# Order of VectorE and ScalarE work in the last group's step of a state-space layer, and 18 identity products left out

**Profile.** How to read it: one execution, slowest core, us unless ns; L and a number is a source line. 1 busy time by engine, 2 the same in 40 slices (tenths; PEclk the granted TensorE clock), 3 DMA queues, 4 the chain that set the end, 5 groups by cost and what they waited for, 6 DMA issues and landing times.

```text
span 1371.5 us, 25177 instructions
## 1 busy us (share of the span) xinstructions
PE 1308.7 (95%) x11074; PEld 739.2 (54%) x11074; DVE 483.0 (35%) x740; ACT 361.1 (26%) x508; POOL 37.7 (3%) x62
## 2 busy tenths in 40 slices
PE   8999999999999999999999999999988999987885
PEld 7778888888899987443334333344332343332231
DVE  7775555446689984320111210120110120110112
ACT  6764444335578863200000100000000000000101
POOL 1000000000002221000000000000000000000000
PEclk9999999999999999999999999999999999999998
DMA  9345555555665646999999999999999999999994
GB/s 332 99 160 193 182 194 185 185 187 172 170 176 153 240 159 257 404 424 426 425 428 424 425 426 425 426 427 424 426 426 426 424 426 426 425 427 426 425 427 168
DMA packets 86221, 445.11 MB, mean 325 GB/s; under 512 B 7472, under 2 KB 33344, under 8 KB 62432
## 3 DMA queue, kind: packets, MB, share of 16 engines
q1 hardware_dynamic: 80688, 432.04, 79.0%
q10 hardware_dynamic: 5088, 10.75, 2.2%
q0 software_dynamic: 336, 0.71, 0.2%
HBM read 442.43 MB, written 1.05 MB: 323 GB/s over the span
## 4 chain that ended last, share of the span: by engine, by line
PE 74%; DMA 20%; DVE 3%; ACT 1%; DVEq 1%; issue 1%; SPq 0%; ACTq 0%
PE bank L1358 24%; PE bank L1376 12%; DMA e_ring<-moe_w_gu_in 12%; PE bank L851 10%; PE bank L853 10%; PE bank L852 10%; DMA e_ring<-moe_w_down_in 7%; PE bank L1326 1%; PE bank L1345 1%; DVE w_lo L1489 1%; DMA ring<-swa_w_qkv_in 1%; DVE acc L1825 1%; PE bank L1216 1%; ACT w_hi L558 1%; PE bank L1074 0%
## 5 line engine op out<-in xcount | busy, mean ns | idle before, releaser
L1358 PE MATMUL bank<-e_ring,xgT 128*32 128x512 f32 (+1 forms) x4864 | 467.8, 541 | 22.4 <-DMA e_ring<-moe_w_gu_in 21.1
L1358 PEld LDWEIGHTS bank<-e_ring,xgT 128*32 128x32 f32 x4864 | 155.3, 110 | 334.2 <-issue 294.4
L1376 PE MATMUL bank<-e_ring,m_hT 128*32 128x512 f32 (+1 forms) x2464 | 234.8, 538 | 18.3 <-DMA e_ring<-moe_w_down_in 18.3
L1489 DVE TENSOR_TENSOR w_lo<-ring,w_hi 128x2048 fp32r<-128x2048 f32 (+1 forms) x84 | 191.8, 2287 | 108.8 <-ACT w_hi L558 108.6
L558 ACT ACTIVATE w_hi<-ring 128x2048 fp32r<-128x2048 f32 (+1 forms) x84 | 158.9, 1895 | 127.9 <-PE bank L853 120.1
L1376 PEld LDWEIGHTS bank<-e_ring,m_hT 128*32 128x32 f32 x2464 | 78.5, 110 | 169.1 <-issue 126.6
L851 PE MATMUL bank<-w_hi,hT_hi 128*128 128x512 f32 (+1 forms) x336 | 130.8, 389 | 2.3 <-DVE w_lo L1489 1.9
L852 PE MATMUL bank<-w_lo,hT_hi 128*128 128x512 f32 (+1 forms) x336 | 129.1, 384 | 0.0
L853 PE MATMUL bank<-w_hi,hT_lo 128*128 128x512 f32 (+1 forms) x336 | 129.1, 384 | 0.0
L2059 DVE TENSOR_TENSOR m_sg<-m_sg,bank 128x512 f32<-128x512 f32 (+1 forms) x38 | 22.3, 613 | 229.3 <-PE bank L1358 229.3
L2073 DVE COPY m_sg<-bank 32x512 f32<-32x512 f32 (+1 forms) x22 | 13.4, 609 | 239.2 <-PE bank L1376 238.9
(11 more groups left out here) (350 smaller groups left out, 1215.7 us busy)
## 6 DMA issues: line engine op xcount, KB each, us to landing
e_ring<-moe_w_gu_in SPq DMA_DIRECT2D x128, 1792.0 KB, 33.9
e_ring<-moe_w_down_in SPq DMA_DIRECT2D x55, 2048.0 KB, 35.5
ring<-ffn_w_gu_in SPq DMA_DIRECT2D x28, 1024.0 KB, 5.2
ring<-ffn_w_down_in SPq DMA_DIRECT2D x14, 1024.0 KB, 4.9
ring<-ssm_w_in_in SPq DMA_DIRECT2D x8, 1024.0 KB, 5.1
ring<-ssm_w_in_in SPq DMA_DIRECT2D x16, 512.0 KB, 3.9
ring<-ssm_w_in_in SPq DMA_DIRECT2D x32, 256.0 KB, 4.6
ring<-ssm_w_out_in ACTq DMA_DIRECT2D x8, 1024.0 KB, 5.0
```

The lines of the kernel that those rows point to most:

```text
L1358: ins = pe.matmul(hidden_bank(s, b)[quad_of(q)].rearrange("p (m v) -> p m v", v=STRIP), xgT[:, k, quad_of(b)], columns_of(e_slot(p * LAYER ...
L1376: ins = pe.matmul(bank[DOWN[b]][quad_of(q), 0:columns.stop - columns.start], m_hT[:, DOWN_ROWS * c + r, rows], wv[:, columns], start=(c == ...
L1489: dve.tensor_tensor(w_lo[:, m % RING, 0:w], ring[:, m % RING, 0:w], w_hi[:, m % SPLIT, 0:w].bitcast(F32), ALU.subtract).then_inc(lo_ready, 1)
```

**Timings so far.**

- time, median of 3: 1373.28 us (1373.19 to 1374.88)
- the profiled execution: time, span: 1373.21 us, 1371.5 us
- TensorE, VectorE, ScalarE, GpSimd busy: 1308.7, 483.0, 361.1, 37.7 us
- chain that ended last: TensorE, DMA, VectorE: 74%, 20%, 3%
- granted TensorE clock 490.38 to 496.30, 496.30 to 500.40 us: 1.00, 1.00
- granted TensorE clock 550 to 560, 560 to 570, 570 to 580 us: 1.00, 0.83, 1.00
- TensorE busy 540 to 550, 550 to 560, 560 to 570 us: 8.99, 8.79, 8.90 of 10 us

**Task.**

```python
def mamba2_ssd(h, w_in, conv_w, conv_b, dt_bias, a_log, d_skip, norm_g, w_out):
    zxbcdt = h @ w_in
    z, xbc, dt = jnp.split(zxbcdt, [SSM_D_INNER, SSM_D_INNER + SSM_CONV_DIM], axis=-1)
    xbc = jax.nn.silu(_causal_dwconv(xbc, conv_w, conv_b))      # 4 taps
    xs, bm, cm = jnp.split(xbc, [SSM_D_INNER, SSM_D_INNER + SSM_GROUPS * SSM_STATE], axis=-1)
...
    y = _ssd_scan(xs, dt, a, bm, cm)      # (C B^T * decay) @ (x dt), by groups
    y = y + xs * d_skip.reshape(SSM_GROUPS, rep)[..., None].astype(xs.dtype)
    y = y.reshape(bsz, seq, SSM_D_INNER)
    y = rmsnorm(y * jax.nn.silu(z), norm_g)
    return y @ w_out
```

**Patch.** In step s = G - 1 VectorE now gates group G - 3, weights and crosses the decays of group G - 2, and convolves group G - 1 after that; the call that makes the low parts up to the third chunk of w_out closes the step. On ScalarE the third exponential of group G - 2 and the high parts of Y of group G - 3 stand ahead of the Silus of group G - 1, and the high part of w_out's third chunk stands behind them. On TensorE the 18 identity products are gone, `cross_decay(G - 2)` comes before the first output product, and the third output product of tile 0 comes behind the Y products of group G - 2. In the other steps the order is that of before. The lines that the new functions of VectorE replace are left out here; their operations are the same.

```diff
@@ -721,6 +721,19 @@
                 if g + 1 < G:
                     act.activation(decay_stat[:, (g + 1) % 2], decay_of, ACT.Copy,
                                    scale=of_group[:, g + 1:g + 2]).then_inc(c_stat, 1)
+
+            def cross_exponentials(g):
+
+                act.wait_ge(c_abx, g + 1)
+                act.activation(arg[:, 2], bank[4][:].rearrange("p (r t) -> p r t", r=REP), ACT.Exp).then_inc(c_exp, 1)
+
+            def y_hi(g):
+
+                act.wait_ge(c_gated, g + 1)
+                for k in range(2):
+                    act.activation(yT_hi[:, 2 * g + k], yg_T[:, k], ACT.Copy,
+                                   scale=vT[:, 32 + 2 * g + k:33 + 2 * g + k]).then_inc(c_yThi, 1)
+
             for s in range(G + 2):
                 tiles = (2 * s, 2 * s + 1, KI + s, KI + G + s)
                 if s == G - 1:
@@ -740,9 +753,12 @@
                     if s == 0:
                         act.wait_ge(c_parts, 1)
                         act.activation(decay_stat[:, 0], decay_of, ACT.Copy, scale=of_group[:, 0:1]).then_inc(c_stat, 1)
-                    ahead(GR0 + 2 * s + (3 if s < G - 1 else 4))
+                    ahead(GR0 + 2 * s + 3)
                     if s >= 1:
                         decay_exponentials(s - 1)
+                    if s == G - 1:
+                        cross_exponentials(G - 2)
+                        y_hi(G - 3)
                     if s == 0:
                         ahead(GR0 + 4)
                     act.wait_ge(c_conv, s + 1)
@@ -757,16 +773,10 @@
                     ahead(SO0 + 2 * (s - G + 1))
                 if s == G:
                     decay_exponentials(G - 1)
-                g = s - 2
-                if g >= 0:
-                    act.wait_ge(c_gated, g + 1)
-                    for k in range(2):
-                        act.activation(yT_hi[:, 2 * g + k], yg_T[:, k], ACT.Copy,
-                                       scale=vT[:, 32 + 2 * g + k:33 + 2 * g + k]).then_inc(c_yThi, 1)
-                g = s - 1
-                if 0 <= g < G:
-                    act.wait_ge(c_abx, g + 1)
-                    act.activation(arg[:, 2], bank[4][:].rearrange("p (r t) -> p r t", r=REP), ACT.Exp).then_inc(c_exp, 1)
+                if s >= 2 and s != G - 1:
+                    y_hi(s - 2)
+                if 1 <= s <= G and s != G - 1:
+                    cross_exponentials(s - 1)
             ahead(MOE0 - 1)
             act.wait_ge(c_var, 1)
             act.activation(st[:, 4, 4:6], st[:, 4, 2:4], ACT.Sqrt).then_inc(c_sqrt, 1)
@@ -1195,14 +1205,10 @@
                             if i == 3 or (i == 1 and half == 1):
                                 ins.then_inc((c_proj, chunk_used)[i // 2], 1)
                 if s == G:
+                    cross_decay(G - 2)
                     pe.wait_ge(c_u, 2 * G)
-                    for c in range(3):
-                        if c == 2:
-                            pe.wait_ge(c_exp0, 2 * G - 2)
-                            turn(3, 18)
+                    for c in range(2):
                         out_product(c, (0,))
-                        if c == 0:
-                            cross_decay(G - 2)
                 g = s - 2
                 if g >= 0:
                     z_transposes(g)
@@ -1219,6 +1225,8 @@
                             ins = pe.matmul(o[:, P:T], Xdt[:, 1, r * 64:(r + 1) * 64], arg[:, 1, r],
                                             start=False, stop=True)
                     ins.then_inc(c_y, 1)
+                if s == G:
+                    out_product(2, (0,))
                 g = s - 1
                 if 0 <= g < G:
 
@@ -1815,64 +1823,88 @@
             ahead(GR0 + 3)
             decay_parts()
             dve.wait_ge(c_zs, 8)
+            def convolution(s):
+                dve.wait_ge(c_u, 2 * s + 2)
+                for tap in range(CONV - 1):
+                    for i, ct in enumerate((2 * s, 2 * s + 1, KI + s, KI + G + s)):
+                        ins = dve.scalar_tensor_tensor(acc[:, i], U[:, i, tap:tap + T], cwT[:, tap, ct:ct + 1],
+                                                       acc[:, i], ALU.mult, ALU.add)
+                    if tap < CONV - 2:
+                        dve.drain()
+                ins.then_inc(c_conv, 1)
+            def gated(g):
+                dve.wait_ge(c_y, g + 1)
+                if g >= 1:
+                    dve.wait_ge(c_sq, g)
+                for k in range(2):
+                    ins = dve.scalar_tensor_tensor(yg_T[:, k], XC[g % 3][:, k], skip[:, 2 * g + k:2 * g + k + 1],
+                                                   bank[6][:, k * T:(k + 1) * T], ALU.mult, ALU.add)
+                ins.then_inc(c_yadd, 1)
+                dve.drain()
+                dve.tensor_tensor(yg_T, yg_T, bank[7][:].rearrange("p (k n) -> p k n", k=2),
+                                  ALU.mult).then_inc(c_gated, 1)
+            def weighted(g):
+                hs = slice(g * REP, (g + 1) * REP)
+                dve.wait_ge(c_xT, g + 1)
+                if g >= 1:
+                    dve.wait_ge(c_y, g)
+                for t in range(TT):
+                    xt = bank[2][:, t * T:(t + 1) * T].rearrange("p (r c) -> p r c", r=REP)
+                    ins = dve.tensor_tensor(Xdt[:, t].rearrange("p (r c) -> p r c", r=REP), xt,
+                                            by_t[9][:, t, hs].unsqueeze(2).to_broadcast([P, REP, 64]), ALU.mult)
+                ins.then_inc(c_xd, 1)
+                dve.wait_ge(c_cb, g + 1)
+                cb = bank[5][:, 0:3 * P].rearrange("p (b c) -> p b c", b=3)
+                for b, of in ((0, 0), (1, 2)):
+                    dve.wait_ge(c_exp0, 2 * g + b + 1)
+                    dve.tensor_tensor(arg[:, b], arg[:, b], cb[:, of].unsqueeze(1).to_broadcast([P, REP, P]),
+                                      ALU.mult)
+            def y_lo(g):
+                dve.wait_ge(c_yThi, 2 * g + 2)
+                for k in range(2):
+                    dve.scalar_tensor_tensor(yT_lo[:, 2 * g + k], yg_T[:, k],
+                                             vT[:, 32 + 2 * g + k:33 + 2 * g + k],
+                                             yT_hi[:, 2 * g + k].bitcast(F32), ALU.mult,
+                                             ALU.subtract).then_inc(c_yTsb, 1)
+            def crossed(g):
+                dve.wait_ge(c_exp, g + 1)
+                cb = bank[5][:, P:2 * P].unsqueeze(1).to_broadcast([P, REP, P])
+                dve.tensor_tensor(arg[:, 2], arg[:, 2], cb, ALU.mult).then_inc(c_m, 1)
             for s in range(G + 2):
                 if s == G - 1:
                     ahead(SO0 + 1)
+                    gated(s - 2)
+                    weighted(s - 1)
+                    crossed(s - 1)
+                    convolution(s)
+                    dve.drain()
+                    y_lo(s - 2)
+                    ahead(GR0 + 2 * s + 4)
+                    continue
                 if s < G:
...
+                    convolution(s)
+                    ahead(GR0 + 2 * s + 3)
+                else:
                     ahead(SO0 + 2 * (s - G + 1))
...
+                if s >= 2:
+                    gated(s - 2)
+                if 1 <= s <= G:
+                    weighted(s - 1)
+                if s >= 2:
+                    y_lo(s - 2)
+                if 1 <= s <= G:
+                    crossed(s - 1)
                 if s < G:
                     ahead(GR0 + 2 * s + 4)
             ahead(MOE0 - 1)
```

More of the change, by code:

```diff
@@ L1820, in _ @@
                     ahead(SO0 + 1)
-                if s < G:
[L1822 to L1830, removed]
@@ L1831, in _ @@
-                if s >= G:
-                    ahead(SO0 + 2 * (s - G + 1))
[L1833 to L1875, removed]
+                    gated(s - 2)
[5 more added lines that the diff above has]
+                    ahead(GR0 + 2 * s + 4)
```

**Forecast.** TensorE was taken to bound the kernel where the change acts. A 7 us idle for 4.02 us removed made it 2.96 us late, plus 1.7 us of clock, together 4.7 us: 1378.0 us, range 1375.6 to 1380.2.

**Effect.** New time over old: 1.0034, so close to no change.

The changed kernel takes 1378.14 us (median of 8, 1377.15 to 1378.93) against 1373.24 us for the kernel before (median of 8). The ratio is 1.0034, with a 95% interval of 1.0025 to 1.0044: 4.9 us slower. The profiled execution took 1378.85 us, its span is 1377.1 us. The engines' busy times are nearly those of before (TensorE 1306.9 us, VectorE 483.2, ScalarE 361.1, GpSimd 37.7): the loss is waiting and slower matmuls, not work.

What follows compares the result with a forecast made beforehand.

Steps and rivals of the forecast that it cites:

- the decays would be early and the Y products would not wait: Group before last: decays ready at 494.3 us, before TensorE ends the second output product at 496.34; Y products end near 498.2.
- The sum of the chain through convolution, Silu, high part and low part: Ahead of tile 0's third output product: 494.26 + 5.15 + 1.71 + 1.96 + 2.13 = 505.21 us; TensorE idle from 498.2, 7 us.
- The net cost without the clock: Third output product of tile 0 ends at 507.97 us, against 505.01 for the last group's decays before: 2.96 us late.
- The clock: After TensorE's 7 us idle, granted clock may drop as before the experts (0.83 over 10 us): estimated loss 1.7 us.
- the delay reaches the end: Everything behind the third output product, expert weight loads included, waits on TensorE's progress, so the loss reaches the kernel's end.
- The strongest way to a time that is not slower: Expert phase hides the delay, its weight stream setting the end: about 1373.5 us; chances given: same 0.12, faster 0.07.
- GpSimd's squares: Now later, they may stretch the low part of w_out's third chunk by about one more us.
- The rival: From the follow-up experiments: leaving out the 18 identity products causes the loss, the new order being harmless; no chance given.

**Why the prediction was right.**

The changed kernel took 1378.14 us, 4.90 us more than the kernel before; 1378.0 us was forecast. The main cause, shown: the new order puts the third chunk of w_out behind the last group's convolution and Silus, so TensorE stands idle for 7.09 us ahead of the third output product of tile 0, and then runs most of that product at half clock. In the changed kernel the convolution starts at 494.43 us instead of 490.14, since the decays now come first on VectorE; the Silus follow it, the chunk's high part follows the Silus (501.23 us instead of 487.95), and the low part, without which the product may not start, ends at 505.45 us (503.16 + 2.29). With nothing changed but the high part's place, back ahead of the decay exponentials, the wait fell to 4.33 us and the time from 1378.14 to 1375.06 us.

Point by point:

- That the decays would be early and the Y products would not wait: right. The crossing product, forecast to be ready at 494.3 us, ended at 494.51, and TensorE did the Y products without a pause.
- The sum of the chain through convolution, Silu, high part and low part: forecast 505.21 us for the start of the third output product, measured 505.60, of which 0.27 us was there before the change acts. The idle stretch, forecast at 7.0 us, was 7.09. The terms were the durations of the same operations in the kernel before, set one behind another in the new order; none of them changed by more than 0.2 us.
- The net cost without the clock, the idle stretch less the identity products taken out: forecast 2.96 us. With the idle stretch filled with 30 identity products the clock stayed at 1.00, and the stretch between two fixed points (the z transposes ahead of everything that differs, and the last group's third decay product behind it) was 3.05 us longer than before; the time was 3.25 us up.
- The clock: forecast as an estimate of 1.7 us, from a dip to 0.83 over 10 us elsewhere in the trace. The third output product took 4.56 us instead of 2.85, so 1.71 us more, and the 30 identity products took 1.8 us out of the stretch and 1.7 us out of the time. That the clock would fall in the idle stretch was the mechanism, and it held; that the size fits so well is partly luck, since the price was carried over from a dip elsewhere, and behind other waits in this place it came to 1.6 and 2.4 us. The Trainium skill (TensorE: Matmul & The Clock Gate, "What's actually happening") names two clock levels, 1.2 and 2.4 GHz; the trace agrees, with a granted clock of 0.50 and 1.00, at which matmuls of 512 columns started 0.43 and 0.23 us apart.
- That the delay reaches the end: right. It was 4.83 us where the change acts, 5.10 us at the first expert matmul, 4.90 us in the time. The strongest way to a time that is not slower, that the expert phase would hide it, did not happen: in the program the weight loads of the experts wait for chunks that the output products use up, and the first load issued behind the change came at 521.30 us instead of 516.20, as late as TensorE's work.
- GpSimd's squares, which I feared would lengthen the low part by another microsecond, did not: the low part took 2.29 us, and GpSimd was done when it started.

The parts add up. Counted from start to start on TensorE, the identity products give back 3.93 us; the wait, from the start of the last Y products to that of the third output product, costs 7.16 us (7.48 instead of 0.32); the clock costs 1.71 us; and the last group's decays and transposes behind it take 2.38 us instead of 2.49. That is -3.93 + 7.16 + 1.71 - 0.11 = 4.83 us, as measured between the two fixed points.

The rival, that the loss comes from leaving out the identity products, falls: the kernel before without them, and otherwise unchanged, took 1371.61 us (ratio 0.9992, 0.9983 to 1.0001). There they had filled waits of 1.31 and 1.59 us, in which the clock held. In the new order 30 of them gave back 1.7 us of the 4.9, by keeping the clock up; the wait itself stayed.

The late chunk is not all that the new order costs. With both parts of the third chunk made ahead of the convolution the wait for it was gone, but the kernel took 1376.37 us, where I had forecast 1373.3: TensorE then waited 1.15 us for the Silus and 3.22 us for the last group's weighting, and the next product, nearly all of it at half clock, took 2.4 us longer. VectorE is full in this stretch (7.76 of 8 us from 490 to 498 us in the changed kernel), and there the low part, moved ahead, delayed the convolution, the Silus and the weighting, which TensorE needs as well. No kernel measured here with the new order beat the kernel before.

**What to carry to other kernels.**

When an order of work is changed, look for what stands behind the moved work in the same engine's queue: here a weight chunk's two parts, the high one 13 us later and the low one 8 us later than before. The durations of the operations of before, set end to end in the new order, engine by engine, up to the first wait of the engine that sets the end, gave the start of the third output product as 505.21 us, for 505.60 measured. They do not give the clock: with both parts of the chunk moved ahead of the convolution, the starts came out nearly right and the time was still 3 us above the forecast of 1373.3 us, 2.4 us of it by the clock. An idle stretch on TensorE can have a second price, paid by what runs after it (here 1.7 us behind 7.09); it shows in the granted clock of the stretch behind and in the pace of the matmuls there.

**What the runs showed of the hardware.**

- The clock's price did not grow with the wait. Behind the wait of 7.09 us the next product took 4.56 us instead of 2.85, 1.7 us longer; behind 4.33 us (only the high part moved back) 507.07 - 502.66 = 4.41 us, 1.6 us longer; behind 3.22 us, with 1.15 us of another wait shortly before (both parts made early), 5.25 us instead of 2.86, 2.4 us longer, at a granted clock of 0.50 from 508 to 512 us. Behind waits of 1.31 and 1.59 us (the kernel before without its identity products) the clock stayed at 1.00.
- Beside a low part that started first, at 500.23 us, GpSimd's squaring that started at 500.39 us took 3.02 us instead of 1.04, while the low part kept its 2.29 us. The Trainium skill (SBUF — State Buffer, "SBUF: two separate sides") says that VectorE, with two inputs in SBUF, and GpSimd contend for a shared pair of ports and that the one that starts first keeps it for the whole instruction; this overlap agrees.
